# Hybrid conv / HGRN2 decoder step: the per-head sums of squares by ScalarE's accumulator, in eight chunks, in place of two VectorE reductions

## What was changed

ScalarE squares each of the 8 chunks by an activation of its own, with `accum_out` writing the chunk's sum to a column of `small`. VectorE's two reductions, and ScalarE's wait for them, are gone. ScalarE waits for its own last square before the root.

```diff
-                    + [f"s{c}" for c in range(CK)] + ["r0", "r1", "rs", "rss", "on0", "on1", "ons"])
-        AR = Events(sem("rec_act"), ["vh", "vt", "kts", "os", "sqs", "kt", "sq0", "sq1", "sd", "sds"])
+                    + [f"s{c}" for c in range(CK)] + ["rs", "rss", "on0", "on1", "ons"])
+        AR = Events(sem("rec_act"), ["vh", "vt", "kts", "os", "sqs", "kt", "sq", "sd", "sds"])
...
                 elif s == 10:
                     act.wait_ge(PR.sem, PR.at(h, "o1"))
-                    for half in range(2):
-                        A(r_sq[:, half * 512:(half + 1) * 512], bank[3 + half][:, :], ACT.Square).then_inc(AR.now(f"sq{half}"), 1)
-                    act.wait_ge(VR.sem, VR.at(h, "r1"))
+                    for c in range(CK):
+                        ins = A(r_sq[:, c * P:(c + 1) * P], bank[3 + c // 4][:, c % 4 * P:(c % 4 + 1) * P], ACT.Square,
+                                accum_out=small[:, c:c + 1])
+                    ins.then_inc(AR.now("sq"), 1)
+                    act.wait_ge(AR.sem, AR.at(h, "sq"))
                     A(small[:, 16:16 + CK], small[:, 0:CK], ACT.Sqrt, bias=eps[:, :], scale=1.0 / P).then_inc(AR.now("sd"), 1)
...
                 elif s == 10:
-                    for half in range(2):
-                        dve.wait_ge(AR.sem, AR.at(h, f"sq{half}"))
-                        V.tensor_reduce(small[:, 4 * half:4 * half + 4], r_sq[:, half * 512:(half + 1) * 512]
-                                        .rearrange("p (c v) -> p c v", c=4), AX.X, ALU.add).then_inc(VR.now(f"r{half}"), 1)
                     dve.wait_ge(AR.sem, AR.at(h, "sd"))
```

## The computation

```python
def rms_norm(x, g):
    xf = x.astype(jnp.float32)
    y = xf * lax.rsqrt(jnp.mean(xf * xf, axis=-1, keepdims=True) + RMS_EPS)
    return (y * g.astype(jnp.float32)).astype(x.dtype)

def hgrn_branch(h, w_in, lb, g_onorm, w_out, s0):
    ...
    o, S = hgrn2_chunked(q, k, v, log_f, s0)
    o = rms_norm(o, g_onorm).reshape(b, T, BRANCH).astype(h.dtype)
    y = (o * jax.nn.silu(z)) @ w_out
    return y, S
```

## The kernel as it stood

| | |
|---|---|
| median of 3 runs | 1115.7 us (1115.69 to 1116.22) |
| span of the profiled execution | 1114.2 us |
| TensorE busy | 1094.1 us (98%), granted clock full throughout |
| VectorE busy | 734.3 us (66%) |
| ScalarE busy | 374.5 us (34%) |
| VectorE busy in 561.5 to 569.5 us | 7.98 of 8 us |
| VectorE busy in 569.5 to 577.5 us | 7.86 of 8 us |
| TensorE waits for the copy of L1867, at the products of L797 | once, 0.9 us |

### Its profile

The page is one execution under the profiler, slowest core; times in us unless marked ns, Lnnn a source line. Parts: engine busy times, 40 slices in busy tenths (PEclk is TensorE's granted clock), DMA queues, the critical chain, the costliest instruction groups (busy, mean ns, idle before and its releaser), DMA issues.

```text
span 1114.2 us, 19873 instructions
## 1 busy us (share of the span) xinstructions
PE 1094.1 (98%) x7739; PEld 1035.1 (93%) x7739; DVE 734.3 (66%) x1301; ACT 374.5 (34%) x706; POOL 28.3 (3%) x36
## 2 busy tenths in 40 slices
PE   6999999999999999999999999999999999999998
PEld 6999999999999888899999999999999999987885
DVE  7798777767768366618576574856659476485246
ACT  7443343333335344521241321314132241432223
POOL 2000000000000000000010010100101001010000
PEclk9999999999999999999999999999999999999999
DMA  6102211211212532212121111111121120222043
GB/s 224 31 22 74 77 39 38 75 38 54 58 38 76 191 114 100 81 38 58 39 60 39 41 56 48 48 56 34 44 59 48 46 59 23 68 63 77 31 180 122
DMA packets 93315, 74.28 MB, mean 67 GB/s; under 512 B 2519, under 2 KB 85528, under 8 KB 93274
## 3 DMA queue, kind: packets, MB, share of 16 engines
q1 hardware_dynamic: 75482, 64.80, 18.7%
q10 hardware_dynamic: 17792, 8.91, 2.7%
HBM read 60.26 MB, written 13.44 MB: 66 GB/s over the span
## 4 chain that ended last, share of the span: by engine, by line
PE 91%; DVE 5%; DMA 2%; issue 1%; ACT 1%; SPq 0%; DVEq 0%; ACTq 0%
PE bank L547 33%; PE bank L595 23%; PE bank L694 16%; PE bank L767 4%; PE bank L567 2%; PE bank L762 1%; DMA wraw<-in_w_in 1%; PE bank L815 1%; PE bank L797 1%; PE bank L840 1%; PE bank L847 1%; PE bank L849 1%; DMA arena<-in_x_prompt 1%; PE bank L709 1%; PE bank L675 1%
## 5 line engine op out<-in xcount | busy, mean ns | idle before, releaser
L547 PE MATMUL bank<-reg_a,wsplit 128*128 128x352 f32 x2304 | 389.9, 326 | 0.6 <-ACT arena L1217 0.6
L547 PEld LDWEIGHTS bank<-reg_a,wsplit 128*128 128x128 f32 x2304 | 368.3, 188 | 4.4 <-issue 2.3
L595 PE MATMUL bank<-reg_a,wsplit 128*128 128x264 f32 x1344 | 165.6, 284 | 0.0
L595 PEld LDWEIGHTS bank<-reg_a,wsplit 128*128 128x128 f32 x1344 | 164.1, 188 | 0.2 <-DVE arena L1557 0.2
L595 PE MATMUL bank<-reg_b,w_ring 128*128 128x264 f32 x1008 | 124.7, 284 | 0.4 <-DVE wraw L1519 0.4
L595 PEld LDWEIGHTS bank<-reg_b,w_ring 128*128 128x128 f32 x1008 | 123.3, 188 | 0.6 <-DVE wraw L1519 0.6
L694 PE MATMUL bank<-reg_a,reg_b 128*128 128x512 f32 x288 | 69.9, 396 | 1.0 <-DVE reg_a L1399 1.0
L694 PE MATMUL bank<-reg_b,reg_a 128*128 128x512 f32 x288 | 68.7, 395 | 0.0
L694 PEld LDWEIGHTS bank<-reg_a,reg_b 128*128 128x128 f32 x288 | 53.8, 188 | 14.4 <-DVE reg_a L1399 1.7
L694 PEld LDWEIGHTS bank<-reg_b,reg_a 128*128 128x128 f32 x288 | 53.9, 188 | 12.6
L1782 DVE TENSOR_TENSOR arena<-arena,r_tt 128x512 f32<-128x512 f32 x40 | 27.6, 691 | 51.2 <-PE bank L767 47.6
(11 more groups left out here) (247 smaller groups left out, 1504.7 us busy)
## 6 DMA issues: line engine op xcount, KB each, us to landing
wraw<-in_w_in SPq DMA_DIRECT2D x64, 512.0 KB, 4.2
arena<-in_x_prompt SPq DMA_DIRECT2D x16, 512.0 KB, 3.5
wraw<-in_w_out SPq DMA_DIRECT2D x16, 512.0 KB, 3.3
x_scratch<-arena SPq DMA_DIRECT2D x8, 512.0 KB, 2.6
arena<-in_state_hgrn ACTq DMA_DIRECT2D x8, 512.0 KB, 3.9
out<-arena ACTq DMA_DIRECT2D x8, 512.0 KB, 2.9
arena<-x_scratch SPq DMA_DIRECT2D x8, 512.0 KB, 3.3
out<-arena SPq DMA_DIRECT2D x7, 512.0 KB, 2.6
```

The costliest lines, as they stand in the source:

```text
L547: mm = nc.tensor.matmul(bank[b][:, 0:CH], w[wi][:, k, :], rhs[hi], start=(k == 0 and i == 0), stop=(k == KT - 1 and i == 2))
L595: mm = nc.tensor.matmul(bank[banks[q]][:, 0:QT], w[wi][:, k, :], B_OP[name][hi][:, k, q * QT:(q + 1) * QT], start=(start and k == 0 and i ...
```

## On the chip

Run time stayed within half a per cent, up by 0.26%.

The changed kernel takes 1119.06 us (1118.05 to 1119.71) against 1116.08 us of the kernel before in the same series, 12 runs each. The ratio is 1.0026 with a 95% interval of 1.0019 to 1.0033, so it is slower by about 3 us.

The account below looks back on a forecast made before the run. TensorE, busy 98% of the span, was taken as the bound, so only making it wait counts. Six loop passes at 3.3 us plus 0.6 us for the last head gave +3.9 us: 1119.6, given as 1119.5 us, range 1117.2 to 1121.8.

Parts of the forecast that it names:

- The removed reductions bought nothing: Step 10: the root's table load, starting at 562.61 right behind the squares, hides both VectorE reductions, so removing them gains nothing.
- VectorE works without a gap up to the copy, so the whole shift arrives: From root to sample-value copy at 581.58: VectorE has no gap, so the copy comes the full 1.4 us later.
- The 7.86 us of the second stretch: VectorE's claimed busy time in the second 8 us of 561.5 to 577.5 us, read as almost no idle time.
- the price of one accumulated square: ScalarE, step 10: 0.31 us per 128-wide square with accumulator read, about 2.5 us for eight, against 1.10 us before.
- the wait in a pass: TensorE before its diagonal products: a stall of some 0.55 us per head, after about 0.85 us of slack.
- Forecast for six passes: The six loop passes from head to head: TensorE's stalls sum to 3.3 us.
- The last head: Seventh step to the next head: TensorE already waits 0.9 us; VectorE idle before the gate absorbs part, loss 0.6 us.
- The strongest way to no loss: Step 10: accumulator reads hide, squares cost near 0.18 us, shift 0.3 us inside slack, time 1115.7; within 0.2% chance 0.19.

## Looking back

### Why the prediction was right, with terms that missed and one misreading

**The outcome.** Forecast were 1119.5 us within 1117.2 to 1121.8 and a slower kernel. Measured were 1119.06 us, slower by 0.26% (0.19 to 0.33). The main cause is lateness. Eight accumulated 128-wide squares take ScalarE 2.19 us up to the load of the root's table, where two 512-wide ones took 1.10 us, so the next head's preparation on VectorE starts 1.09 us later. That preparation ends in a copy for which TensorE's diagonal products wait. Before, the copy ended at 581.86 us and the products began at 582.78, about 0.06 us of which is the signal: 0.86 us of slack. TensorE, which was 98% busy and never waited there in the loop, now waits 0.27 us in every pass from one head to the next. With VectorE's chain made 0.54 us shorter and the squares left as they are, the loop's loss was gone (405.17 us for six passes, as before, against 407.32 us) and the kernel took 1116.75 us. The same cut in the kernel before gave nothing (1115.76 us against 1115.84).

**"The removed reductions bought nothing" held.** Before, ScalarE began to load the root's table at 562.61, as soon as the squares were done, and the load took 1.28 us. The two reductions, from 562.14 for 1.28 us, ended at 563.42 and so inside it. VectorE then sat idle for the root. Taking away 10 us of VectorE's busy time gave back nothing. The Trainium skill (ScalarE: Activation LUTs, section "What ACT_TABLE_LOAD costs") states 1283 ns for the load, and the trace agrees (1283 ns in each of the eight heads). It adds about 1380 ns for a drain; here no such gap shows, since the root started at 563.91, 1.30 us after the load began, and in this case the measurement decides.

**"VectorE works without a gap up to the copy, so the whole shift arrives": the shift held, the reason didn't.** The copy moved from 581.86 to 583.27 us, 1.41 us by the clock of the trace. Less the 0.28 us by which that whole execution started later, it is 1.13 us for the 1.09 us at its source. But VectorE does have a gap on the way, in both kernels. The kernel before:

```profile
564.41 1.28 ACT L1219 ACT_TABLE_LOAD   x1
...
566.06 0.46 ACT L1220 ACTIVATE arena<-bank 128x352 f32<-128x352 f32 x1
...
566.65 0.25 DVE L1809 COPY arena<-arena 128x96 f32<-128x96 f32 x1 [0.49 <-ACT arena L1220]
```

The changed kernel:

```profile
565.77 1.28 ACT L1219 ACT_TABLE_LOAD   x1
...
567.43 0.46 ACT L1220 ACTIVATE arena<-bank 128x352 f32<-128x352 f32 x1
...
568.02 0.25 DVE L1811 COPY arena<-arena 128x96 f32<-128x96 f32 x1 [0.50 <-ACT arena L1220]
```

Behind the root ScalarE loads another table and evacuates the next head's columns, and VectorE waits 0.49 us for the last of these before it prepares them. That evacuation came 567.43 - 566.06 - 0.28 = 1.09 us later, so the gap stayed (0.49 and 0.50 us) and absorbed nothing. The lateness travels over ScalarE up to there, and only then over VectorE; the reciprocals and the scaling have 0.49 us to spare. The table of the profile before hides this gap: its 7.98 us for VectorE in 561.5 to 569.5 us is the column of TensorE's weight loads (PEld). VectorE (DVE) was busy for 5.98 us:

```profile
core 0: us, PE busy (x) PEld busy (x) DVE busy (x) ACT busy (x) POOL busy (x), PEclk, DMA share, GB/s
561.50:569.50 8.00, 8.00 (x53) 7.98 (x53) 5.98 (x13) 6.11 (x10) 0.00 (x0) 1.00 0.10 30
```

So the shift arrived whole for another reason than the one given. The 7.86 us of the second stretch are read rightly: from the copy at 566.65 on, VectorE works almost without a gap.

The test from the other side held as well. With one bank squared whole and the other in four accumulated pieces the copy still came 0.27 us ahead of TensorE, the six passes took 405.20 us, and the kernel took 1116.28 us against 1115.84. Half of the accumulated squares cost the loop nothing, so they don't carry a price of their own: what exceeds the slack does.

**The term that was too large: the price of one accumulated square.** The prediction took 0.31 us each, 2.5 us for eight, from a 32-partition square in step 5 that reads on-chip memory and writes its squares to a matmul bank. Those of the change read the bank and write on-chip memory. They start 0.25 us apart, 0.16 us for the square up to the read of the accumulator and 0.09 us for the read. In step 5 the square takes 0.21 us up to its read (599.02 to 599.23) and the read 0.10 us:

```profile
599.23 0.18 ACT L1281 ACTIVATION_READ_ACCUMULATOR bank<-r_os 32x1 f32 x1
```

So most of the 0.06 us lies in the square itself; whether its source, its target or its 32 partitions make it wasn't tried. The shift was 1.09 us and not 1.4, and the wait in a pass 0.27 us and not 0.55.

**A term that was missing: the lost overlap.** Behind a wait the diagonal products take longer: the first part of step 3 took 1.98 us in place of 1.88, with its weight loads no longer ahead of its products. That is 0.10 us per wait, with the 0.27 us nearly the 0.36 us by which a pass grew. Forecast for six passes were 3.3 us, measured 2.15. Without the missing term the six waits alone would be 1.6 us, so this omission hid a part of the overestimate.

**The last head** was forecast at 0.6 us and lost 0.70, and here the number is near by luck. The path to the last head's diagonal products isn't like the other six: ScalarE prepares the q, k and f, and VectorE's gate (the product of output and gate) waited for TensorE. The kernel before, then the changed one:

```profile
975.49 1.57 DVE L1830 SCALAR_TENSOR_TENSOR arena<-bank,cst,arena 128x512 f32<-128x512 f32 x3 [0.85 <-PE bank L776]
```

```profile
978.66 1.57 DVE L1832 SCALAR_TENSOR_TENSOR arena<-bank,cst,arena 128x512 f32<-128x512 f32 x3 [0.52 <-ACT arena L1344]
```

Now it waits for ScalarE. Of a shift of 1.4 us the prediction let 0.8 be absorbed there; the shift was 1.09 us, and 1.09 - 0.70 = 0.39 us were absorbed. Both terms were too large, and they cancelled. Shortening VectorE's chain did nothing there (+0.73 us), which fits.

**How near the number came.** The forecast added 3.9 us to the 1115.7 us of the kernel before (1119.6, given as 1119.5). In the series of the result that kernel took 1116.08 us, and the change added 3.0 us. So the increase was overestimated by 0.9 us, and 0.4 us of that is hidden by the other starting point.

**The strongest way to no loss didn't happen.** It was that the reads of the accumulator hide and each square costs 0.18 us like a plain one. The squares without their reads do come near that, with 0.16 us to the read, but the read stands in ScalarE's queue and adds 0.09 us. Still, no loss was closer than the forecast had it. At 0.21 us per square (seven of them, then 0.43 us from the last one's start to the load, 1.90 us in all, an estimate from these numbers) the shift would have been 0.80 us, inside the slack of the loop.

**Nor was it the accumulator as such.** The kernel before, both reductions kept, with three plain 512-wide squares ahead of the real ones, was 1.48 us late at the table load and took 1122.59 us, more than the changed kernel. In its profiled execution, which took 1121.14 us, the six passes grew by 4.36 us, or 0.73 each, which is 1.48 - 0.86 + 0.10 = 0.72.

### What to carry to other kernels

Before work is taken from one engine and given to another, look at what ends the wait behind it. Here a table load already hid the reductions, so only the other engine's longer squares counted. Follow the chain from the changed place to the next point where the busiest engine meets it, and measure the slack there. A shift inside the slack cost the loop nothing (0.62 us against 0.86), and one beyond it costs the excess in every pass and the lost overlap besides. A gap on the way absorbs nothing when the engine that ends it is late by the same. Take the price of an instruction from one with the same source, target and partitions, since an accumulated 128-wide square was 0.25 us in one place and 0.31 us in another.

### What the runs showed of the hardware

- An activation with an accumulator is two entries in ScalarE's timeline, the ACTIVATE and an ACTIVATION_READ_ACCUMULATOR. Squares of 128x128 from a matmul bank started 0.25 us apart. In a series the durations that the profile gives grow, from 0.27 to 0.32 us for the square and from 0.19 to 0.25 us for the read, while the distance of the starts stays. The distance is what counts for a sum.
- From the start of the last read to the table load it took 0.27 us (563.71 to 563.98), and 0.32 us where four were accumulated. That is some three times the 0.09 us from a read to the next square. What the load waits for wasn't tried.
- A further plain 512-wide square cost 0.49 us (three: 1.48 us), and 352-wide evacuations started 0.36 us apart (566.06 after 565.70 before the change): 0.13 us for 160 columns, about 0.8 ns each. The Trainium skill (ScalarE: Activation LUTs, section "Step-by-step: what each stage is for") states 0.833 ns per element for every function, and the trace agrees. Of the 0.25 us of an accumulated 128-wide square, little more than 0.1 us is then columns, an estimate by the trace's 0.8 ns. The rest doesn't go with the width, and is paid eight times in place of two.
- TensorE pays for a short wait about 0.10 us more than the wait lasts, 1.98 against 1.88 us from the first diagonal products (L797) to those of the sample tokens behind them (L799). Without a wait the weights of the first product began to load 0.16 us ahead of it; behind a wait they began with it. That this is the whole 0.10 us wasn't tried apart.
